# The opening of a hybrid decoder layer reordered: w_ada's first quarter ahead of the weights, the first piece by channels, the first convolution tap on ScalarE

**Trace summary.** One profiled execution on the slowest core, in us unless ns is written; L12 is line 12 of the kernel. 1 busy time (PEld: TensorE's weight loads), 2 busy tenths in 40 slices (PEclk: granted clock), 3 DMA queues, 4 the chain that ended last, 5 costly groups with the idle time before them and its releaser, 6 DMA issues.

```text
span 673.5 us, 9323 instructions; the slowest of 8 cores (668.7 to 673.5 us)
## 1 busy us (share of the span) xinstructions
PE 631.9 (94%) x3342; PEld 519.1 (77%) x3342; DVE 404.9 (60%) x791; ACT 311.7 (46%) x586; POOL 216.1 (32%) x223
## 2 busy tenths in 40 slices
PE   4399999999999998999999999999999899999997
PEld 1286677777887788978888878878889688888886
DVE  1586672554799994752241224584357779888834
ACT  4345862313423433552131315453336777777941
POOL 0000200113322134442132426466456533415740
PEclk9599999999999999999999999999999999999999
DMA  8999963463222235664142295784847563523431
GB/s 231 328 272 303 272 188 116 138 206 110 85 103 94 79 126 161 179 177 127 48 140 79 73 198 129 158 179 113 166 87 217 182 229 127 161 91 126 128 124 63
DMA packets 34594, 102.90 MB, mean 153 GB/s; under 512 B 4627, under 2 KB 6035, under 8 KB 31092
## 3 DMA queue, kind: packets, MB, share of 16 engines
q1 hardware_dynamic: 28756, 83.92, 45.3%
q0 software_dynamic: 5792, 18.39, 7.9%
HBM read 83.25 MB, written 19.04 MB: 152 GB/s over the span
## 4 chain that ended last, share of the span: by engine, by line
PE 49%; DVE 16%; issue 13%; DMA 12%; POOL 4%; ACT 3%; SPq 2%; DVEq 0%; ACTq 0%; POOLq 0%
PE ps L786 20%; PE ps L798 9%; PE ps L758 8%; DMA x_rows<-in_x_rows 3%; DVE conv L1428 3%; PE ps L2051 3%; DMA ada_land<-in_w_ada 2%; DMA land<-in_w_tiles 2%; DVE ring L443 2%; DVE conv L1424 2%; DMA memory<-scratch_v_m 2%; PE ps L867 2%; PE ps L728 1%; PE ps L2013 1%; DMA land<-in_w_groups 1%
## 5 line engine op out<-in xcount | busy, mean ns | idle before, releaser
L798 PE MATMUL ps<-h_second,ring 128*128 128x256 f32 (+2 forms) x528 | 81.3, 312 | 2.4 <-POOL ring L443 1.6
L798 PEld LDWEIGHTS ps<-h_second,ring 128*128 128x128 f32 x528 | 72.7, 188 | 9.5 <-issue 2.0
L786 PE MATMUL ps<-ring,h_first 128*128 128x512 f32 x288 | 70.7, 397 | 1.5 <-POOL ring L443 1.4
L786 PE MATMUL ps<-ring,h_second 128*128 128x512 f32 x288 | 71.7, 398 | 0.0
L786 PEld LDWEIGHTS ps<-ring,h_first 128*128 128x128 f32 x288 | 53.8, 188 | 15.9 <-POOL ring L443 2.3
L786 PEld LDWEIGHTS ps<-ring,h_second 128*128 128x128 f32 x288 | 53.1, 188 | 11.7
L2112 DVE TENSOR_TENSOR probs<-ps,probs 128x512 fp32r<-128x512 f32 x64 | 44.1, 689 | 23.0 <-ACT probs L2218 22.2
L758 PE MATMUL ps<-ring,h_first 128*128 128x512 f32 x192 | 50.1, 414 | 5.4 <-DVE h_first L1382 5.1
L1042 ACT ACTIVATE stag<-ps 128x512 f32<-128x512 f32 x30 | 17.8, 596 | 80.7 <-PE ps L786 50.8
L606 POOL DMA_DIRECT2D scratch_v_m<-stag x14 | 11.2, 798 | 136.7 <-ACT stag L1042 136.7
L758 PEld LDWEIGHTS ps<-ring,h_first 128*128 128x128 f32 x192 | 36.8, 195 | 16.7 <-DVE h_first L1382 6.8
(11 more groups left out here) (269 smaller groups left out, 1299.6 us busy)
## 6 DMA issues: line engine op xcount, KB each, us to landing
land<-in_w_tiles SPq DMA_DIRECT2D x48, 256.0 KB, 3.7
xb<-in_xT SPq DMA_DIRECT2D x16, 512.0 KB, 12.3
ada_land<-in_w_ada SPq DMA_DIRECT2D x8, 1024.0 KB, 18.7
land<-in_w_groups SPq DMA_DIRECT2D x32, 256.0 KB, 4.7
pair<-scratch_g SPq DMA_DIRECT2D x8, 1024.0 KB, 6.4
x_rows<-in_x_rows SPq DMA_DIRECT2D x3, 2048.0 KB, 21.3
xb<-in_w_ada_gate SPq DMA_DIRECT2D x8, 512.0 KB, 6.2
scratch_k_f<-stag POOLq DMA_DIRECT2D x16, 256.0 KB, 4.9
```

The lines of the kernel that those rows point to most:

```text
L786: ins = pe.matmul(bank, tokens(x, k, tok), piece[:, w, :], start=(k == 0 and x == 0 and w == 0), stop=(k == KT - 1 and x == 1))
L798: ins = pe.matmul(out, piece[:, w, k % 4 * P:(k % 4 + 1) * P], tokens(x, k, tok), start=(k == 0 and w == 0 and x == 0), stop=(k == KT - 1 ...
```

**Old kernel.**

| | before |
|---|---|
| time, three runs | 676.79, 691.3, 691.58 us |
| the profiled execution, its time | 675.34 us |
| the profiled execution, its span (slowest core) | 673.5 us |
| spans of the eight cores | 668.7 to 673.5 us |
| TensorE (PE) busy | 631.9 us, 94% |
| VectorE (DVE) busy | 404.9 us, 60% |
| ScalarE (ACT) busy | 311.7 us, 46% |
| GpSimd (POOL) busy | 216.1 us, 32% |
| moved by DMA | 102.90 MB, mean 153 GB/s |

**Task.**

```python
mod = c @ w_ada[l] + b_ada[l]
shift, scale, gate = jnp.split(mod, 3, axis=-1)
h = rms_norm(x, norm_g[l]) * (1.0 + scale[:, None, :]) + shift[:, None, :]
u = h @ w_in[l]
(m_q, m_k, m_v, m_o, m_z, m_i, m_f, f_q, f_k, f_v, f_z, f_f) = jnp.split(u, SPLIT_IDX, axis=-1)
qk = jax.nn.silu(causal_depthwise_conv(jnp.concatenate([m_q, m_k], axis=-1), conv_w[l], conv_b[l]))   # 4 taps
...
h_m = mlstm_chunkwise(mq, mk, mv, ig, lf)             # 4 heads x 128
...
h_f = forgetting_attention(fq, fk, fv, logf)          # 8 heads x 64, causal
...
y = jnp.concatenate([y_m, y_f], axis=-1) @ w_out[l]
x = x + gate[:, None, :] * y
```

**Patch.** The second half of w_ada's first quarter is loaded ahead of the first two weight pieces, and the small arrays, now on a semaphore of their own, behind them. VectorE makes all four sums of the first quarter, so TensorE's column for it is gone and the host turns that tile. The first block's first piece is split by its two k: ScalarE modulates the first and then rounds weights 0 and 1, VectorE subtracts for each k by itself, and TensorE takes all four row tiles for k = 0 and then for k = 1; the second quarter's column runs after the 18th of these 24 matmuls, not after the 12th. In the convolution ScalarE makes the first tap (scale and bias in one activation, read ahead of the edge's reset), VectorE the other three, and the small products with a start flag become tensor by tensor products. In the second stage GpSimd takes a pair's first diagonal ahead of its values' remainders, and ScalarE rounds the values at steps 1 and 3, not 5 and 7, of every even head but the first. Some semaphores are merged.

```diff
-    BY_VECTOR = 3
+    BY_VECTOR = [4, 3, 3, 3]
...
         load_ada(0, 0)
+        load_ada(0, 1)
         load_w(0)
         load_w(1)
         for name, dst in (("w_gates", wg_land), ("fcols", fcols), ("resets", resets)):
-            sp.dma_start(dst[tuple(slice(None) for _ in dst.shape)], a[name]).then_inc(ada_landed[1], 16)
-        load_ada(0, 1)
+            sp.dma_start(dst[tuple(slice(None) for _ in dst.shape)], a[name]).then_inc(small_landed, 16)
...
+        def first_piece_of_h():
+
+            for k in range(2):
+                pe.wait_ge(h_done if k else h_begun, 1)
+                wait_low(pe, k)
+                for t in range(4):
+                    for x, w in ((0, 0), (0, 1), (1, 0)):
+                        pe.matmul(ps[:, bank_of(t), :], tokens(x, k, slice(t * P, (t + 1) * P)), ring[ring_slot(k)][:, w, :],
+                                  start=(k == 0 and x == 0 and w == 0), stop=False)
+                    if k == 1 and t == 1:
+                        ada_column(1)
+
         def project_block(b):
 
             for j in range(4):
+                if b == 0 and j == 0:
+                    first_piece_of_h()
+                    gates_piece(0, 0)
+                    continue
...
         first_sums()
-        ada_column(0)
...
                     ins = act.activation(tokens(0, k, slice(0, NB)), x, ACT.Identity, bias=shift[:, k:k + 1], scale=gain[:, k:k + 1])
-                    if i == XK - 1:
-                        ins.then_inc(h_high, 1)
+                    ins.then_inc(h_high, 1)
                 act.activation(x, x, ACT.Identity, bias=shift[:, k:k + 1], scale=gain[:, k:k + 1]).then_inc(modulated, 1)
+                if k == 0 and q == 0:
+                    weights(0)
+                    weights(1)
...
+        def first_tap(n):
+            kind, i, b = UNITS[n]
+            j = convolved_before(n)
+            ch = M_HEADS + i - KM0 if kind == "key" else i - QM0
+            width, first = (NB, HALO) if kind == "key" else (OWN, CONV_K)
+            act.wait_ge(taken_by["scalar"], taken_count(n))
+            if j > 1:
+                act.wait_ge(key_ready, j - 1)
+            act.activation(conv_at(j), ubuf[u_slot(j)][:, first:first + width], ACT.Identity,
+                           bias=cols[:, C_CONV_B + ch:C_CONV_B + ch + 1], scale=tap(ch, HALO)).then_inc(tap_ready, 1)
...
         first_inverse_root()
-        for quarter in range(QUARTERS):
+        modulate(0)
+        for quarter in range(1, QUARTERS):
...
                 raw(n)
+                first_tap(n)
                 if convolves(n - 1):
...
+        def split_first(k):
+
+            tok = slice(0, NB)
+            dve.wait_ge(modulated, k + 1)
+            dve.wait_ge(h_high, k + 1)
+            dve.tensor_sub(tokens(1, k, tok), xb[:, 0, k, :], tokens(0, k, tok).bitcast(F32)).then_inc(h_done if k else h_begun, 1)
...
-            dve.tensor_scalar(edge, edge, start, None, ALU.mult).then_inc(edge_ready, 1)
-            dve.wait_ge(edge_ready, j + 1)
-            if j > 1:
-
-                dve.wait_ge(key_ready, j - 1)
+            dve.wait_ge(tap_ready, j + 1)
+            dve.tensor_mul(edge, edge, start.broadcast_to([P, HALO])).then_inc(conv_step, 1)
             acc_c = conv_at(j)
-            dve.tensor_scalar(acc_c, u[:, first:first + width], tap(ch, HALO), cols[:, C_CONV_B + ch:C_CONV_B + ch + 1],
-                              ALU.mult, ALU.add).then_inc(conv_step, 1)
...
         modulation(0)
+        normalize(0)
         weigh(0, 2)
-        normalize(0)
+        weigh(0, 3)
         modulation(1)
         for quarter in range(QUARTERS):
-            if quarter + 1 < QUARTERS:
-                normalize(quarter + 1)
+            if quarter == 0:
+                write_low(dve, 0)
+                split_first(0)
+                write_low(dve, 1)
+                split_first(1)
+                normalize(1)
+                split_gates()
             else:
-                logit_gains()
...
             split_query(2 * n)
+            diagonal(2 * n)
             pair_values_low(n)
-            diagonal(2 * n)
             split_query(2 * n + 1)
...
-                if u % 2 == 0 and u // 2 + 1 < PAIRS and i in (5, 7):
-                    values_high(u // 2 + 1, i // 2 - 2)
+                if u % 2 == 0 and u // 2 + 1 < PAIRS and i in ((1, 3) if u else (5, 7)):
+                    values_high(u // 2 + 1, i // 2 % 2)
```

More of the change, by code:

```diff
@@ L340, in stage_one @@
     QUARTERS = 4
-    BY_VECTOR = 3
+    BY_VECTOR = [4, 3, 3, 3]
     ROOT_STEPS = 6
-    par_landed = sem("par_landed")
+    par_landed, small_landed = sem("par_landed"), sem("small_landed")
     x_landed = [sem(f"x_landed{i}") for i in range(X_RING)]
@@ L352, in stage_one @@
     mod_step = sem("mod_step")
-    squared, pairs_added, sums_done, rstd_log = sem("squared"), sem("pairs_added"), sem("sums_done"), sem("rstd_log")
+    squared, pairs_added, sums_done = sem("squared"), sem("pairs_added"), sem("sums_done")
     tok_step, roots_ready = sem("tok_step"), sem("roots_ready")
     rstd_ready, normalized, modulated = sem("rstd_ready"), sem("normalized"), sem("modulated")
-    h_high, h_done = sem("h_high"), sem("h_done")
+    h_high, h_begun, h_done = sem("h_high"), sem("h_begun"), sem("h_done")
     w_high, w_low_by = sem("w_high"), {"vector": sem("w_low_by_vector"), "gpsimd": sem("w_low_by_gpsimd")}
@@ L364, in stage_one @@
     halo_ready, tail_ready, conv_step, sig_ready = sem("halo_ready"), sem("tail_ready"), sem("conv_step"), sem("sig_ready")
-    edge_ready, key_ready = sem("edge_ready"), sem("key_ready")
+    tap_ready, key_ready = sem("tap_ready"), sem("key_ready")
     key_stored = [sem(f"key_stored{i}") for i in range(U_RING)]
@@ L392, in stage_one @@
         "o_psum", "o_ready", "half_ready", "num_ready", "den_step", "hidden_ready"))
-    stats_ready, moments_ready, m_root, normed, yt_psum = (sem(n) for n in (
-        "stats_ready", "moments_ready", "m_root", "normed", "yt_psum"))
+    moments_ready, m_root, normed, yt_psum = (sem(n) for n in (
+        "moments_ready", "m_root", "normed", "yt_psum"))
     ym_ready = sem("ym_ready")
@@ L424, in mods_after @@
     def mods_after(k):
-        return k // 2 * 5 + (5 if k % 2 else 2)
+        return 2 * (k + 1) if k < 2 else k // 2 * 5 - 1 + (5 if k % 2 else 2)
     def landing(n):
@@ L709, in spread_roots @@
             if b == 1:
-                pe.wait_ge(rstd_log, 1)
+                pe.wait_ge(rstd_ready, 2)
             else:
@@ L718, in ada_column @@
         def ada_column(quarter):
[L720 to L724, removed]
+            pe.wait_ge(ada_landed[2 * quarter + 1], 16)
+            if quarter >= 3:
                 pe.wait_ge(mod_step, mods_after(2 * quarter - 3))
@@ L981, in first_inverse_root @@
             act.wait_ge(sums_done, 1)
-            act.activation(rt[:, :], ps[:, BANK_SUMS, :], ACT.Ln, bias=eps[:, 0:1], scale=1.0 / D_MODEL).then_inc(rstd_log, 1)
-            act.wait_ge(rstd_log, 1)
+            act.activation(rt[:, :], ps[:, BANK_SUMS, :], ACT.Ln, bias=eps[:, 0:1], scale=1.0 / D_MODEL).then_inc(rstd_ready, 1)
+            act.wait_ge(rstd_ready, 1)
             act.activation(rt[:, :], rt[:, :], ACT.Exp, scale=-0.5).then_inc(rstd_ready, 1)
@@ L1186, in root @@
         def root(m):
-            act.wait_ge(moments_ready, m + 1)
+            act.wait_ge(moments_ready, 2 * (m + 1))
             act.activation(m_rstd[:, :], moments[:, :, 1], ACT.Ln, bias=eps[:, 0:1]).then_inc(m_root, 1)
@@ L1307, in split_gates @@
         def split_gates():
+            dve.wait_ge(small_landed, 3 * 16)
             dve.memset(wg[:, :, :].bitcast(F32), 0.0).then_inc(wg_step, 1)
@@ L1330, in weigh @@
         def weigh(quarter, at):
[L1332 to L1335, removed]
+            dve.wait_ge(ada_landed[2 * quarter + at // 2], 16)
             tile = ada_land[:, quarter, 2 * at:2 * at + 2, :]
@@ L1343, in modulation @@
             quarter = k // 2
-            dve.wait_ge(ada_added, BY_VECTOR * quarter + (3 if k % 2 else 2))
-            if k % 2 == 0:
+            dve.wait_ge(ada_added, sum(BY_VECTOR[:quarter]) + (BY_VECTOR[quarter] if k % 2 else 2))
+            if k % 2 == 0 or k < 2:
                 both = mod[:, 0:2 * KT].rearrange("p (s j) -> p s j", s=2)[:, :, k:k + 1]
@@ L1350, in modulation @@
                 dve.tensor_add(shift[:, k:k + 1], shift[:, k:k + 1], cols[:, C_SHIFT + k:C_SHIFT + k + 1]).then_inc(mod_step, 1)
-                dve.wait_ge(ada_done, quarter + 1)
+                dve.wait_ge(ada_done, quarter)
                 dve.tensor_add(scale[:, k:k + 1], ps[:, ADA_BANK + quarter % 2, 0:1], cols[:, C_SHIFT + KT + k:C_SHIFT + KT + k + 1]
@@ L1363, in normalize @@
             if q < 4:
-                dve.wait_ge(rstd_ready, 1)
+                dve.wait_ge(rstd_ready, 2)
             else:
@@ L1380, in split_h @@
                 dve.tensor_copy(tokens(0, slices, tok), xb[:, q % X_RING]).then_inc(h_high, 1)
-            dve.wait_ge(h_high, q + 1)
```

(37 more changed lines are left out.)

**Estimate beforehand.** Where the change acts first, the kernel was taken as bound by transfers, then by a loop between TensorE and VectorE. Gains of 3.5 + 1.5 + 0.75, some 6 us, from 676.8 us gave 671 us, range 664 to 677.

**Effect.** New time over old: 1.0162, so slower.

The change took 686.12 us (median of four executions, 683.86 to 689.01), the kernel before beside it 684.04 (673.93 to 691.58); the ratio given for the two is 1.0162, 95% interval 1.0082 to 1.0241. That ratio sets the change against the two faster executions of the kernel before (676.79 and 673.93 us; in its profiled one, 675.34, no core's clock was lowered), while in each of the change's four at least four cores' was, so it doesn't compare like with like. In later executions, both kernels on one chip, the change took 681.51 us (median of nine), the kernel before 686.16 (of fifteen).

What follows compares the result with a forecast made beforehand.

Steps and rivals of the forecast that it cites:

- The opening's start: First block: w_ada's half lands about 3 us earlier, first matmul near 27 to 28 us, second piece about 39.5, not 43.56.
- 3 to 4 us should survive into the later blocks: After the first block: this much of the earlier start is kept, as the next block's rows of x also move.
- Queue behind the same bytes: Loads of x's rows for the next block: they wait behind the same bytes, so 3 to 4 us should survive.
- The keys and own tiles: Stretch after the key projections: VectorE enters less late, TensorE idles 4.5 us there; 1 to 2 us gained.
- The rival: Convolved units: ScalarE, awaiting VectorE, frees banks late, 1 us in each of 20; 693 us. Slower by over 2%: 0.03.
- The attention: Last stretch, TensorE idle 10.5 us, mostly the tail, which stays: earlier diagonals and values give 0.5 to 1 us.
- The sum: Whole kernel: gains of 3.5 + 1.5 + 0.75, some 6 us.
- the opening's 3.5 us: First block's earlier start: the 3.5 us of gain counted in the total as surviving into later blocks.
- the 676.8 us of the fastest run before: Whole kernel: the base time from which some 6 us were taken to forecast 671 us.

Runs made afterwards that it cites:

- the opening alone: The kernel before with only the change's new loads, sums and first piece: 676.06 us in one execution, 689.23 to 692.58 us in the other six.

**Why the prediction was wrong.**

It forecast 671 us, range 664 to 677, some 6 us gained. What was measured is a median of 686.12, and 681.51 in nine later executions.

The main cause is TensorE's clock, and the opening makes its fall far more frequent. In each of the change's thirteen executions one pair of neighbouring cores or more (0-1, 2-3, 4-5, 6-7) was lowered, with a mean granted clock under 0.965, and the time is that of the slowest core. Where a trace shows it, such a pair is granted 0.81 of full speed for some 160 us. In the nine later executions the cores that kept their clock ended at 663.3 us in the mean, lowered ones at 677.7; in the kernel before beside them it was 670.8 and 688.9. Of kernels with the new opening (the change, the opening alone, the change with the old second stage, the change with a whole first piece) 27 of 29 executions had a lowered pair; of those without it (the kernel before, the change with the old opening) 14 of 37. The rest of the change with the old opening took 669.49 us, 0.9898 of the kernel before where neither has a lowered pair.

Step by step:

- **The opening's start was read rightly:** w_ada's second half moved ahead of the weights lets the first matmul start earlier. First matmul at 27 to 28 us and second piece near 39.5 were forecast; 25.8 to 28.4 over the eight cores, and 40.1 on the slowest, were measured.
- **"3 to 4 us should survive into the later blocks" was mis-sized: 0.5 us survived.** With the opening alone the key units start at 149.6 us, not 150.1, and cores with a full clock end at 671.6 us in the mean, not 670.8. The prediction saw that the second piece waits for its weights. It didn't reckon with the column for the second piece, which had moved six matmuls back, nor with this, that the rows of x for the second block hardly come earlier: one core's ScalarE waited 6.5 us for them with the opening alone, 0.7 before. "Queue behind the same bytes" was the right reason, and it held for the whole gain.
- **The keys and own tiles: 1 to 2 us forecast, 1.4 measured** (142.7 us against 144.1, the means over cores with a full clock, with the old opening put back). The rival, that ScalarE, waiting for VectorE ahead of each tap, frees the banks late, didn't show: TensorE is busy 48.00 of 48 us in the key projections before and after.
- **The attention: 0.5 to 1 us forecast, 5.3 measured** (95.5 us against 100.75, read in the same way); the term was sized at a seventh of what came. With only the old order of the second stage put back, core 4 is at 101.5 us again, where the kernel before had 101.1. The prediction put most of TensorE's 10.5 us of idle time in the last stretch down to the tail, when 4.1 us of it lay in the attention itself and 4.1 in the tail. In the wait that was traced back, the diagonal came late on GpSimd, behind remainders of 4.6 us that had themselves waited for ScalarE.
- **The sum came near for a core with a full clock (7.5 us gained, 6 forecast), but by luck:** the opening's 3.5 us came to nothing, and the attention gave some 4.5 more than forecast.
- **The step that failed is the base of the sum, "the 676.8 us of the fastest run before":** it takes for granted, without a reason, that all cores keep their clock. The change had no such execution in thirteen; a lowered core ended 14.4 us behind the others in the mean, which is more than the whole gain. The other two executions before, 691.3 and 691.58 us, were the sign that this kernel also runs with a lowered clock, and that a change which touches when TensorE starts might alter how often.

How the opening does it is shown in part. With one wait added, which leaves half of the cores as early as in the change and holds their partners back by 3.2 to 4.5 us, lowered pairs went to 2 of 28; with the kernels of the new opening it was 44 of 116, and 10 of 32 for the one of them that ran on the same chip, the change with the first piece whole. In the traces all four pairs whose cores ended the first piece within 0.21 us of each other fell as soon as their second piece began, and none of the 28 others did. The added wait also starts the partners later, so the distance is not separated from the later start of those cores. In the kernel before, the chain that ends at the first matmul goes back to the landing of w_ada's second half (25.64 us on core 4), in the new opening to that of its first half (17.71 us on core 6); and partners end the first piece 1.2 us apart in the mean over five profiles, 2.6 over the two without the new opening. That this nearness is why they fall more often is argued from these few traces, not shown. Nor is it shown why some pairs fall at 70 to 76 us without having started together, or why a pair that ran 0.2 us apart from 104.5 to 151 us kept its clock.

**What to carry to other kernels.**

Read span and granted clock of every core before reading any line: a time that is a maximum over eight cores can rise while the schedule on each core got better. When the executions of the kernel before lie in two groups, a forecast from the lower one needs a word on what sets the group, and a change to the start of dense matmuls is a candidate for altering it. An earlier start is worth only what the next transfer behind it can follow; the larger gain here lay in the second stage's order on GpSimd and ScalarE (the two were not told apart), to which no busy share pointed.

**What the runs showed of the hardware.**

The clock has a third level here, 0.81, and pairs of cores take it together. The Trainium skill, "TensorE: Matmul & The Clock Gate", section "Seeing it yourself", tells of a peak-current limit that takes a whole die of four cores to 13/16 (81.2%) once a third core on it starts dense matmuls, and holds it while the load lasts. The level agrees with the 0.81 of these traces. The rest differs in the traces: in the profile of the kernel before all eight cores run dense matmuls from 103 to 247 us at 1.00, pair 0-1 fell alone in the kernel with the whole first piece, and the clock came back in the midst of the load. In the seven lowered pairs with a trace it was low from 41.6 to 199.5 us, 43.3 to 202.8, 43.3 to 202, 44 to 204.2, 70.7 to 229.7, 75.5 to 236 and 75.3 to 237.5: 158 to 162 us each, wherever in the kernel it began. In two executions without a trace, 729.75 us of the change and 727.08 of the kernel before, all four cores of one die had a mean granted clock of 0.83 to 0.85. That would fit a die held at 0.81 for nearly the whole span, but no trace here shows it.

A waiting TensorE also pays on its return: on core 1 of the change it stood idle for 3.50 us ahead of 63.61 us, was then granted 0.50, and its next twelve matmuls took 4.59 us; on core 4, with 2.02 us of idle time and no fall, they took 3.35. The stretch on core 1:

```profile
64.00:66.00 2.00, 2.00 (x4) 0.90 (x3) 0.42 (x1) 0.00 (x0) 0.00 (x0) 0.50 1.01 244
```
